# Routed stages of a float32 transformer kernel: where the slot index, the gates, the overflow flag and Silu's table are handled

**Trace summary.** How to read it: one execution, slowest core, us unless ns; L and a number is a source line. 1 busy time by engine, 2 the same in 40 slices (tenths; PEclk the granted TensorE clock), 3 DMA queues, 4 the chain that set the end, 5 groups by cost and what they waited for, 6 DMA issues and landing times.

```text
span 2191.0 us, 30076 instructions
## 1 busy us (share of the span) xinstructions
PE 2073.4 (95%) x9684; PEld 1685.8 (77%) x9684; DVE 1705.6 (78%) x2276; ACT 1421.6 (65%) x1889; POOL 126.3 (6%) x122
## 2 busy tenths in 40 slices
PE   8998898998897999999898799999999999999998
PEld 7975687875686887888675688888888888888886
DVE  4755798764898756444776699999999999999997
ACT  5672686452785644444452588888888888888885
POOL 1000000000100000111110100000000000000000
PEclk9998899997999999999999899999999999999999
DMA  7326697244895446652342599999999999999995
GB/s 278 118 78 281 258 387 276 88 168 154 330 393 209 173 154 240 238 203 77 115 172 98 202 377 377 385 380 381 376 387 375 389 371 388 372 383 378 367 404 202
DMA packets 88339, 601.54 MB, mean 275 GB/s; under 512 B 10336, under 2 KB 10400, under 8 KB 19776
## 3 DMA queue, kind: packets, MB, share of 16 engines
q1 hardware_dynamic: 79744, 570.40, 66.6%
q0 software_dynamic: 8512, 30.05, 4.5%
HBM read 585.11 MB, written 15.30 MB: 274 GB/s over the span
## 4 chain that ended last, share of the span: by engine, by line
PE 84%; DVE 8%; ACT 2%; issue 2%; DMA 2%; POOL 1%; DVEq 0%; SPq 0%; ACTq 0%; POOLq 0%
PE bank L498 24%; PE bank L500 24%; PE bank L499 24%; PE bank L1024 2%; PE bank L1470 2%; PE bank L622 1%; PE bank L2926 1%; PE bank L1512 1%; DMA arena<-token_rows,slots 1%; DVE pj_lo L535 1%; DVE small L394 1%; DMA pieces<-in_pieces 1%; DVE dn_lo L1819 1%; PE bank L1500 1%; DMA slots<-slot_table_m 1%
## 5 line engine op out<-in xcount | busy, mean ns | idle before, releaser
L1819 DVE TENSOR_TENSOR gu_lo<-ffw_gu,gu_hi 128x1024 fp32r<-128x1024 f32 x620 | 755.1, 1236 | 105.7 <-ACT gu_hi L1635 89.6
L1635 ACT CAST gu_hi<-ffw_gu 128x1024 fp32r<-128x1024 f32 x620 | 649.4, 1052 | 89.2 <-PE bank L500 59.4
L498 PE MATMUL bank<-gu_hi,xg_lo 128*128 128x512 f32 x1152 | 465.0, 404 | 4.4 <-DVE xg_lo L1819 4.4
L500 PE MATMUL bank<-gu_hi,xg_hi 128*128 128x512 f32 x1152 | 453.6, 394 | 0.0
L499 PE MATMUL bank<-gu_lo,xg_hi 128*128 128x512 f32 x1152 | 453.0, 393 | 0.0
L1819 DVE TENSOR_TENSOR dn_lo<-ffw_d,dn_hi 128x1024 fp32r<-128x1024 f32 x299 | 366.4, 1230 | 30.0 <-ACT dn_hi L1643 20.1
L1643 ACT CAST dn_hi<-ffw_d 128x1024 fp32r<-128x1024 f32 x310 | 326.7, 1056 | 77.2 <-PE bank L500 70.1
L498 PE MATMUL bank<-dn_hi,hidt_lo 128*128 128x512 f32 x664 | 262.1, 395 | 18.8 <-DVE hidt_lo L1819 18.8
L500 PE MATMUL bank<-dn_hi,hidt_hi 128*128 128x512 f32 x664 | 260.6, 392 | 0.0
L499 PE MATMUL bank<-dn_lo,hidt_hi 128*128 128x512 f32 x664 | 260.5, 392 | 0.0
L498 PEld LDWEIGHTS bank<-gu_hi,xg_lo 128*128 128x128 f32 x1152 | 218.8, 190 | 46.7 <-DVE xg_lo L1819 5.4
(11 more groups left out here) (436 smaller groups left out, 2632.3 us busy)
## 6 DMA issues: line engine op xcount, KB each, us to landing
ffw_gu<-in_gate_up_m SPq DMA_DIRECT2D x288, 1024.0 KB, 7.0
ffw_d<-in_down_m SPq DMA_DIRECT2D x144, 1024.0 KB, 8.6
pieces<-in_pieces SPq DMA_DIRECT2D x70, 1024.0 KB, 7.0
ffw_gu<-in_gate_up_ff SPq DMA_DIRECT2D x22, 1024.0 KB, 6.9
ffw_d<-in_down_ff SPq DMA_DIRECT2D x11, 1024.0 KB, 9.0
h<-token_sums POOLq DMA_DIRECT2D x3, 1024.0 KB
pieces<-in_pieces SPq DMA_DIRECT2D x4, 512.0 KB, 7.8
norm_vec<-in_ln_g POOLq DMA_DIRECT2D x4, 512.0 KB, 4.8
```

Source lines behind the costliest of these rows:

```text
L498: nc.tensor.matmul(bank, a_lo, b_hi, start=start, stop=False)
L500: return nc.tensor.matmul(bank, a_hi, b_hi, start=False, stop=stop)
L1635: nc.scalar.copy(gu_hi[:, 2 * k:2 * k + 2, :], ffw_gu[:, blk["slot"], 2 * k:2 * k + 2, :])\
L1819: return V.tensor_tensor(out, x, hi.bitcast(F32), ALU.subtract)
```

**Starting point.**

- median of 3 executions: 2193.31 us (2190.84 to 2196.17)
- profiled execution, its time / its span: 2193.1 us / 2191.0 us
- PE busy: 2073.4 us (95%)
- DVE busy: 1705.6 us (78%)
- ACT busy: 1421.6 us (65%)
- POOL busy: 126.3 us (6%)
- chain that ended last: PE 84%, DVE 8%, ACT 2%, issue 2%, DMA 2%, POOL 1%
- bytes moved: 601.54 MB, mean 275 GB/s

**Task.**

```python
def _hier_moe(x, w_group, b_group, w_expert, b_expert, w_gate, w_up, w_down):
    ...
    g_prob = jax.nn.softmax((t @ w_group + b_group).astype(f32), axis=-1)
    g_p, g_sel = lax.top_k(g_prob, 1)
    ...
    e_prob = jax.nn.softmax(jnp.take_along_axis(e_logits, idx, axis=1)[:, 0], axis=-1)
    top_p, top_i = lax.top_k(e_prob, MOE_TOP_K)
    weights = g_p * top_p / jnp.sum(top_p, axis=-1, keepdims=True)
    ...
    for e in range(MOE_EXPERTS):
        hid = jax.nn.silu(t @ w_gate[e]) * (t @ w_up[e])
        y = y + gate[:, e:e + 1] * (hid @ w_down[e])
    return y.astype(x.dtype).reshape(bsz, s, d)

def _moe_swiglu(h, w_router, w_gate, w_up, w_down):
    logits = (h @ w_router).astype(jnp.float32)
    top_vals, top_idx = lax.top_k(logits, TOP_K)
    top_w = jax.nn.softmax(top_vals, axis=-1)
    gates = jnp.sum(jax.nn.one_hot(top_idx, N_EXPERTS, dtype=jnp.float32) * top_w[..., None], axis=-2)
    out = jnp.zeros_like(h)
    for e in range(N_EXPERTS):
        y = _swiglu(h, w_gate[e], w_up[e], w_down[e])
        out = out + gates[..., e:e + 1].astype(h.dtype) * y
    return out
```

**Patch.**

`slot_records_vector` is split in two. `slot_index_vector` (which choice, its row, its rank, the index) is called inside `route_vector`, ahead of the low parts of unit 0's rows; `slot_gates_vector` (the gates of the record) is called at the end of `route_vector` and raises `route_flag` for the second time. The overflow flag is read behind the units on all three engines. ScalarE loads Silu's table before the casts of the first step.

```diff
--- before.py
+++ after.py
@@ -215,6 +215,7 @@
         SLOTS_MOVED[t] = moves + 2 + (4 if t == "m2" else 2) + 1
         SUMS_MOVED[t] = moves = SLOTS_MOVED[t] + n
     CONST_ALL = 4
+    CHOICES = {"m0": 1, "m1": 1, "m2": 2}
     token_rows = nc.dram_tensor("token_rows", (S + P, D), F32, kind="Internal").ap()
     token_sums = nc.dram_tensor("token_sums", (S + P, D), F32, kind="Internal").ap()
     slot_table = {t: nc.dram_tensor(f"slot_table_{t}", (S * n, RECORD), F32, kind="Internal").ap() for t, n in UNITS.items()}
@@ -762,7 +763,6 @@
     def routed_gpsimd(pool, t):
 
         g, r, q0, n = nc.gpsimd, ROUTER[t], FFS[t][2], UNITS[t]
-        choices = 1 if FFR[t] else 2
 
         def by_tile(ap):
             return ap[0:S].rearrange("(j p) d -> p j d", p=P)
@@ -790,7 +790,7 @@
         g.dma_start(by_tile(token_sums), h if t == "m2" else scaled).then_inc(sem("scratch_moved"), 16)
         pool.wait_ge(sem("route_flag"), 2 * r + 2)
         for j in range(T):
-            for c in range(choices):
+            for c in range(CHOICES[t]):
                 to = bass.IndirectOffsetOnAxis(ap=slot_index.bitcast(U32)[:, j, c:c + 1], axis=0)
                 g.indirect_dma_start(out=slot_table[t], out_offset=to, in_=record[:, j, c, :], in_offset=None)\
                     .then_inc(sem("scratch_moved"), 16)
@@ -1620,8 +1620,8 @@
             gate_up_tensor(pe, st, x_of(0), pair)
         pe.wait_ge(sem("first_gates"), ROUTER[t] + 1)
         permute_tensor(pe, sem("permuted"))
+        units(pe, t, unit)
         flag = overflow_flag(pe, t)
-        units(pe, t, unit)
         overflow_tensor(pe, t, flag)
 
 
@@ -1792,9 +1792,10 @@
             sums_copy_scalar(act, t, u, last)
         row_x_scalar(act, t)
         rows_hi_scalar(act, q0, 0)
+        nc.scalar.preload_act_table(ACT.Silu)
         begin(make_step(t, 0, 0, 0), make_step(t, 0, 0, 1))
+        units(act, t, unit)
         flag = overflow_flag(act, t)
-        units(act, t, unit)
         overflow_scalar(act, t, flag)
 
 
@@ -1967,9 +1968,8 @@
         hidden_vector(dve, st)
         gu_lo_vector(dve, following, (3,))
         down_lo_vector(dve, st, (0, 1))
-        slot_records_vector(t)
+        units(dve, t, unit)
         flag = overflow_flag(dve, t)
-        units(dve, t, unit)
         dve.wait_ge(sem("scatter_read"), 4 * (ROUTER[t] + 1))
         overflow_vector(dve, t, flag)
 
@@ -2250,6 +2250,7 @@
         if grouped:
             best_two()
             exponents()
+        slot_index_vector(t)
         rows_lo_vector(dve, FFS[t][2], 0)
         vlink(V.tensor_scalar(r_sum[:, 0], r_sum[:, 0], SLOTS + 0.5, None, ALU.is_gt))
         vlink(V.tensor_copy(flags[:, ROUTER[t]:ROUTER[t] + 1], r_sum[:, 0]), sem("route_flag"))
@@ -2268,27 +2269,32 @@
         else:
             vlink(V.tensor_copy(gates[:, :, 0:8], r_two))
         vlink(V.tensor_copy(unit_gate, gates[:, :, 0:4]), sem("first_gates"))
-
-    def slot_records_vector(t):
-
-        n, choices = UNITS[t], 1 if FFR[t] else 2
-        part = s_part[:, :, 0:choices, :]
-        row, ranks, index = (x[:, :, 0:choices] for x in (s_row, s_rank, slot_index))
-
-        def of_choice(values, out, *done):
-            vlink(V.tensor_tensor(part, s_hot[:, :, 0:choices, :], over(values, 2, choices), ALU.mult))
-            vlink(V.tensor_reduce(out=out, in_=part, axis=AX, op=ALU.add), *done)
+        slot_gates_vector(t)
+
+    def of_choice_vector(t, values, out, *done):
+        part = s_part[:, :, 0:CHOICES[t], :]
+        vlink(V.tensor_tensor(part, s_hot[:, :, 0:CHOICES[t], :], over(values, 2, CHOICES[t]), ALU.mult))
+        vlink(V.tensor_reduce(out=out, in_=part, axis=AX, op=ALU.add), *done)
+
+    def slot_index_vector(t):
+
+        n = UNITS[t]
+        row, ranks, index = (x[:, :, 0:CHOICES[t]] for x in (s_row, s_rank, slot_index))
         if FFR[t]:
             vlink(V.tensor_copy(s_hot[:, :, 0, :], member))
-            vlink(V.tensor_copy(record[:, :, 0, 1:5], r_two[:, :, 0:4]))
         else:
             vlink(V.tensor_copy(s_hot[:, :, 0, :], r_one))
             vlink(V.tensor_tensor(s_hot[:, :, 1, :], member, r_one, ALU.subtract))
-            of_choice(gates[:, :, 0:8], record[:, :, :, 1])
-        of_choice(row_of, row)
-        of_choice(over(rank, 1, T), ranks)
+        of_choice_vector(t, row_of, row)
+        of_choice_vector(t, over(rank, 1, T), ranks)
         vlink(V.scalar_tensor_tensor(out=row, in0=row, scalar=float(n), in1=ranks, op0=ALU.mult, op1=ALU.subtract))
-        vlink(V.tensor_scalar(index, row, float(8 - n), None, ALU.add), sem("route_flag"))
+        vlink(V.tensor_scalar(index, row, float(8 - n), None, ALU.add))
+
+    def slot_gates_vector(t):
+        if FFR[t]:
+            vlink(V.tensor_copy(record[:, :, 0, 1:5], r_two[:, :, 0:4]), sem("route_flag"))
+        else:
+            of_choice_vector(t, gates[:, :, 0:8], record[:, :, :, 1], sem("route_flag"))
 
     def routed_tiles_vector(dve, t, i):
 
```

**Estimate beforehand.** TensorE was taken to set the end in all three routed stages. Gains of 8.4 us in each of m0 and m1 and 2.5 in m2 made 19.3, less 3 for DMA: 16.3, to 2177.0 us; range 2168 to 2187.

**Effect.** Run time went down by 1.2%.

The changed kernel takes 2166.43 us (median of 4, 2165.38 to 2170.48), the kernel before, with one more execution, 2192.82 us (median of 4): a ratio of 0.9884, 95% interval 0.9872 to 0.9896. The profiled execution took 2167.13 us with a span of 2165.4 us.

The account below looks back on a forecast made before the run.

Parts of the forecast that it names:

- The first hole: TensorE's wait for VectorE's low part of the first hidden tile in m0, m1, m2: 3 us gained a stage.
- the second hole: TensorE's wait for gathered rows in m0 and m1: GpSimd starts 11 us earlier, 9 needed, so 3.9 us close in each.
- The early load of Silu's table: On ScalarE just ahead of the first hidden tile's wait: takes up to 1.28 us off, of which 0.5 was counted.
- The slot records: On VectorE ahead of the first hidden tile: about 1.6 us leave its path.
- The 1.09 us of VectorE's idle time: Behind the slot records, where the overflow flag is read: most of it was to leave VectorE's path.
- The clock: Granted clock behind TensorE's waits: 2.5 us gained in each of m0 and m1, 0.5 in m2.
- The full DMA engines: DMA already full in m0 (1.01 at 424 GB/s): 3 us taken off for weights that cannot come that much earlier.
- The flag's read at the end of the stage: On VectorE's path at the end of each stage: about 1 us given back in each.
- The case against the forecast: Full DMA queues hold back weights and rows, holes only move, late flag reads cost 2 us a stage: 2199 us; slower 0.03.

**Why the direction was right and the forecast gain too small.**

The forecast was 2177.0 us, 16.3 us less than before, with a range of 2168 to 2187 us; 2166.43 us were measured, 26.4 less. "The first hole" is TensorE's wait for VectorE's low part of the first hidden tile (in m0, m1 and m2), "the second hole" its wait for the gathered rows of unit 1 (in m0 and m1).

The main cause of the measured gain: in the two grouped stages (m0 and m1) the time is set by a chain from the slot index over GpSimd's scatters, the table and the gather to the rows of unit 1, and the change starts this chain 13 us earlier (18.35 us behind the start of m0 instead of 31.27). With the index and the gates moved and nothing else, the kernel took 2166.48 us, as much as with the whole change (2166.43, and 2163.72 in a second set). With the whole change in, but GpSimd held back until 33.7 us behind the start of the stage, it took 2193.99 us, no less than the kernel before. m0 and m1 give 20.5 of the 28.2 us that the three stages gain. m2 gives 7.7: there the rows are wanted over 110 us later, and the gain is that VectorE no longer holds up the first hidden tile (4.5 us) and that the clock doesn't fall behind that wait (3.0 us).

Step by step:

- That TensorE stands idle twice at the start of m0 and m1 and once in m2, and that both kinds of hole can be closed: right. The waits of 4.0 and 3.9 us in m0 are 0.34 and 0, those in m1 (3.7 and 3.7) the same, and the 4.9 us in m2 are 0.4.
- The size of the first hole's gain, 3 us a stage: too small. It measured 3.6 us in m0 and 4.5 in m2. The early load of Silu's table was counted with 0.5 us; loaded early with nothing else changed, it shortened this wait by 0.9 us in each stage. The slot records were counted with m0's 1.6 us; m2 has two choices for each token, and there they took 2.1 us (1232.63 to 1234.76 us). That was in the trace and I didn't read it.
- The 1.09 us of VectorE's idle time behind the records, put down to the flag's read, which was to be moved: the time was right, and in m0 the read does hold VectorE, but the flag needn't be moved to get rid of it. With only the flag moved the idle time in m0 fell from 1.09 to 0.15 us and in m2 from 1.40 to 0.72 (what the 0.72 are stays open). With only the index and the gates moved, and the flag still read ahead of the units, it was 0 in both. So the idle time was seen only where operations of 0.2 us stood ahead of the read; behind 2.35 us of down parts there was none. In time the flag's move alone brought nothing (2191.95 against 2191.84 us), since the second hole took what the first lost.
- The second hole of m0 and m1, 3.9 us each: right, with more to spare than forecast. I moved the rows forward by GpSimd's earlier start alone, 11 us, and left the chain's own length as it was. The start came 12.9 us earlier, and the chain's length fell from 22.1 to 16.1 us: its scatters and its read of the table ran with the DMA engines at a share of 0.02 instead of 1.02, and with the same code held back into the full stretch it took 24.1 us. The rows landed 8.9 us before they were wanted. By an estimate from these numbers a chain of 22.1 us would still have been 2.9 us early, so it is the start that closed the hole and not the shorter chain.
- The clock: the term that failed most, in m2. I counted a gain of 0.5 us there and of 2.5 in each of m0 and m1, since I took the first hole to be closed only in part and the clock to fall behind the rest. At the start of the three stages, behind waits for the hidden tile or the rows of 2.8 us and more, the granted clock fell in every profile (0.62 over the next 4.5 us in m0, 0.50 over 6 us in m2, both in the kernel before); behind such waits of 0.3 to 1.9 us it stayed at 1.00. What is left of the first hole, 0.34 to 0.44 us, costs no clock. That gives back half of 6 us in m2, 3.0, and in m0 1.7 behind each hole (0.62 over 4.5 us, and 0.83 over 10 us), 3.4 together. In all m2 gained 7.7 us where 3.5 were forecast ahead of the flag's cost.
- The full DMA engines, for which 3 us were taken off: right in kind and nearly in size. In the changed kernel a gate-up block was issued at 243.0 us and took 13.44 us to land, and TensorE waited 1.32 us behind it; m1 has the same wait of 1.3 us. The chain of waits shows it:

```profile
243.07 13.44 DMA ffw_gu<-in_gate_up_m
256.53 1.06 ACT gu_hi L1635
...
259.30 0.50 PE bank L499
```

- The flag's read at the end of the stage, counted with a loss of 1 us in each: too much. The ends of m0 and m2 grew by 0.31 and 0.37 us (0.1 and 0.4 in the second profile), no more than they scatter: with the flag left ahead of the units they came to +0.6 and -0.4. The end of m1 grew by 1.7 us, but by as much (45.93 against 44.24) with the flag left where it was, so the flag isn't the cause; what is stays open.
- The case against the forecast, that the full queues hold back weights and rows, so that the holes only move (2199 us), didn't come true, yet it is near to what the kernel with GpSimd held back did: there the first hole was closed, the second grew to 14.3 us, and the time was 2194.

The sum, in the profiles: 22.3 us were forecast in the stages ahead of what is given back and 16.3 net; 28.2 were measured net. Of the 12 us between, 4.2 are m2's, 4.7 are m0's and m1's after the 3 us for the DMA engines, and 3 the late flag, whose cost lies in the stages' ends and comes to 0.7 us outside m1. All else together, the ends included, took back 2.6 us. Those stretches scatter from profile to profile with no change in them: over the eight profiles (two of the changed kernel, one of each other) the part ahead of m0 took 202.4 to 206.9 us and the odd mixer 129.0 to 137.4. The odd mixer's 6 us in the first profile of the changed kernel were a fall of the granted clock to 0.52 for 20 us, absent in the second; the same two waits of TensorE, 0.87 and 1.10 us, stood ahead of the place in both, and what brings it on stays open.

The gains of m0 and m1 (9.8 and 10.7 us in one profile, 9.7 and 9.3 in the other) have a scatter of this kind as well. From the start of the stage to the first gate-up matmul m0 and m1 took either 15.3 us at a mean clock of 0.59 to 0.61, or 15.9 us at 0.50, and which of the two isn't tied to an edit: the kernel before had 15.9 in both stages, the changed kernel 15.3 in both in its first profile and 15.9 in m1 in its second. About 0.6 us of a stage's gain is therefore chance.

**What to carry to other kernels.**

Where small dependent transfers (indices, tables, gathers) feed a later step, look at when their chain starts against the big streams: starting it while the DMA engines were idle made its first transfers shorter here, beside the earlier start, and an engine that is 6% busy can hold the whole stage. Two holes in series behind one chain are not two gains: here closing the first alone gave nothing, since the second grew. And when a wait of TensorE shrinks enough (here from 4.9 to 0.4 us), the halved clock behind it can go too, so price the hole with the clock that follows it, read stage by stage.

**What the runs showed of the hardware.**

- The idle time of VectorE behind a chain of small operations and a register read (1.09 us in m0, 1.40 us in m2) vanished when the work ahead of it was long (2.35 us of subtractions), with the read in place. With the small operations in place and the read moved away it was 0.15 us in m0 and 0.72 us in m2.
- GpSimd's read of a 16 KB table landed in 1.9 us with the DMA engines nearly idle, and kept GpSimd waiting 5.09 us with them full. The wait for scatters of 256 records was 1.40 us against 5.09. The gather of 128 rows, issued as the weights started, took 9.3 us against 8.5.
- A load of an activation table took 1.283 us, and moving it out of the way was worth 0.9 us on the path. The Trainium skill, "ScalarE: Activation LUTs", section "What ACT_TABLE_LOAD costs", has about 1283 ns for the load; the trace agrees. The section adds about 1380 ns of drain for every switch to another set, and there the trace differs: in the kernel before, m0, the load began 0.02 us behind the last cast and Silu's activation 0.01 us behind the load.
- In two of eight profiles the granted clock fell to 0.52 and 0.53 for 20 us in the odd mixer, behind waits of TensorE of 0.87 and 1.10 us; it stayed at 1.00 behind the same waits in the second profile of the changed kernel. The odd mixer took 137.0 and 137.4 us in the two, and 129.0 to 131.5 us in the other six.
